# A mixing stage spread over four tile periods on each engine, joined to the scan before it and the feed-forward after it

## The edit

The stage barriers between scan, mixing and feed-forward are gone on all engines. The output projections of tiles 0 and 1 stand ahead of the last chunk's transposes, and the scaling of w_out's rows stands in the scan's last chunk. In the mixing stage the steps of a tile are put into four successive tile periods in each engine's program: product and squares of tile i, residual and second square of tile i-1, scaling and transposes of tile i-2, copies of a pair of tiles after that. Both roots are computed on GpSimd with an add, a multiply-add and a power, on one value per partition. The copies out of PSUM are made by pairs of tiles (256 columns) in two alternating sets of banks. A second buffer holds the product with the gain. The first gate and up matmuls stand between the transposes of tiles 12, 13 and 14, 15.

```diff
...
-        tt = MG1.alloc([D], F32)
+        tt0 = MG1.alloc([D], F32)
...
+        tt = [tt0, outs[2]]
...
+        def pool_outrstd(pool, i):
+            pool.wait_ge(*osq.at(i, 1))
+            pool.tensor_tensor(out=ssa[:, i, 2:3], in0=ssa[:, i, 0:1], in1=ssa[:, i, 1:2], op=ALU.add).then_inc(*ors.inc("sum", i))
+            pool.wait_ge(*ors.at("sum", i))
+            pool.tensor_scalar(out=ssa[:, i, 2:3], in0=ssa[:, i, 2:3], scalar1=1.0 / D, scalar2=EPS, op0=ALU.mult,
+                               op1=ALU.add).then_inc(*ors.inc("mean", i))
+            pool.wait_ge(*ors.at("mean", i))
+            pool.tensor_tensor(out=ssa[:, i, 3:4], in0=ssa[:, i, 2:3], in1=half_neg, op=ALU.pow).then_inc(*ors.inc("rstd", i))
+
+        def pool_ffnrstd(pool, i):
+            pool.wait_ge(*nsq.at(i))
+            pool.tensor_scalar(out=ssb[:, i, 1:2], in0=ssb[:, i, 0:1], scalar1=1.0 / D, scalar2=EPS, op0=ALU.mult,
+                               op1=ALU.add).then_inc(*nrs.inc("mean", i))
+            pool.wait_ge(*nrs.at("mean", i))
+            pool.tensor_tensor(out=ssb[:, i, 1:2], in0=ssb[:, i, 1:2], in1=half_neg, op=ALU.pow).then_inc(*nrs.inc("rstd", i))
+
+        def pool_mix(pool):
+            pool.dma_start(out=woutr, in_=woutr_d.rearrange("(k p) n -> p k n", p=128)).then_inc(*wor_ld.landed())
+            pool_gate_up(pool, 0)
+            for i in range(17):
+                if i < 16:
+                    pool_outrstd(pool, i)
+                if i > 0:
+                    pool_ffnrstd(pool, i - 1)
+                if i == 13:
+                    pool.wait_ge(*omm.at(10, 1))
+                    pool_gate_up(pool, 1)
...
-            pool.wait_ge(*stage.at("scan"))
-            pool.dma_start(out=woutr, in_=woutr_d.rearrange("(k p) n -> p k n", p=128)).then_inc(*wor_ld.landed())
-            pool_gate_up(pool, 0)
-            pool.wait_ge(*stage.at("mix"))
+            pool_mix(pool)
...
-            sp.wait_ge(*ynT.at(17))
-            sp_over(sp, "scan")
+            sp.wait_ge(*xpo.at(17, 3, 1))
             for i in range(16):
                 if i >= 2:
                     sp.wait_ge(*res.at(i - 2))
                 sp.dma_start(out=xt2[i % 2], in_=x_d[i * 128:(i + 1) * 128, :]).then_inc(*x2_ld[i % 2].landed(i))
-            sp.wait_ge(*h2_a.at(3, 6))
-            sp.wait_ge(*h2_a.at(3, 7 - 2))
-            sp.wait_ge(*h2_v.at(3, 7))
-            sp_over(sp, "mix")
...
-            for cc in range(2, NCH + 2):
+            for cc in range(2, NCH + 1):
...
+            if i >= 13:
+                pe.wait_ge(*ynT.at(i + 2))
...
+        def pe_ntr(pe, i):
+            pair = i // 2
+            pe.wait_ge(*ns.at(i))
+            if i % 2 == 0 and pair >= 2:
+                pe.wait_ge(*h2_a.at(pair - 2, 3))
+                pe.wait_ge(*h2_v.at(pair - 2, 7))
+            for j in range(8):
+                col = (j % 4) * 256 + (i % 2) * 128
+                ins = pe.transpose(out=PBH(4 + pair % 2 * 2 + j // 4)[:, col:col + 128], in_=xs2[i % 2][:, j * 128:(j + 1) * 128],
+                                   identity=ident)
+            ins.then_inc(*ntr.inc(i))
+
         def pe_mix(pe):
             pe_out(pe, 0)
             pe_out(pe, 1)
-            for i in range(16):
-                if i + 2 < 16:
-                    pe_out(pe, i + 2)
-                pe.wait_ge(*ns.at(i))
-                if i % 4 == 0 and i > 0:
-                    pe.wait_ge(*h2_a.at(i // 4 - 1, 5))
-                    pe.wait_ge(*h2_v.at(i // 4 - 1, 7))
-                for j in range(8):
-                    col = (j % 2) * 512 + (i % 4) * 128
-                    ins = pe.transpose(out=PBH(4 + j // 2)[:, col:col + 128], in_=xs2[i % 2][:, j * 128:(j + 1) * 128], identity=ident)
-                ins.then_inc(*ntr.inc(i))
+            pe.wait_ge(*ynT.at(16))
+            pe_ytr(pe, 17)
+            for i in range(1, 15):
+                pe_out(pe, i + 1)
+                if i >= 2:
+                    pe_ntr(pe, i - 2)
...
+            else:
+                pe.wait_ge(*omul.at(14 + tg, 1))
+                pe.wait_ge(*h2_a.at(2 * tg + 1, 3))
+                pe.wait_ge(*h2_v.at(2 * tg + 1, 7))
...
+                        pe_gate_up(pe, hh, fc, tg)
+                        if hh == 0 and fc == 0 and tg == 0:
+                            pe_ntr(pe, 13)
+                        elif hh == 0 and fc == 0:
+                            pe_ntr(pe, 14)
+                            pe_ntr(pe, 15)
+                if hh == 0:
+                    pe.wait_ge(*h2_a.at(7, 3))
+                    pe.wait_ge(*h2_v.at(7, 7))
                 pe_down(pe, hh, 0)
...
-        def act_rstd(act, out, ssum, width, done, *event):
-
-            act.activation(out=out, in_=ssum, func=AF.Ln, scale=1.0 / width, bias=epsb).then_inc(*done.inc("ln", *event))
-            act.wait_ge(*done.at("ln", *event))
-            act.activation(out=out, in_=out, func=AF.Exp, scale=-0.5).then_inc(*done.inc("rstd", *event))
...
-        def act_mix_r1(act, i):
-            act.wait_ge(*oss.at(i))
-            act_rstd(act, ssa[:, i, 3:4], ssa[:, i, 2:3], D, ors, i)
-
         def act_mix_s2(act, i):
             act.wait_ge(*res.at(i))
             if i > 0:
-                act.wait_ge(*nsq.at("sq", i - 1))
-            act.activation(out=junkg2, in_=xres[:, i, :], func=AF.Square, accum_out=ssb[:, i, 0:1]).then_inc(*nsq.inc("sq", i))
-            act.wait_ge(*nsq.at("sq", i))
-            act_rstd(act, ssb[:, i, 1:2], ssb[:, i, 0:1], D, nsq, i)
+                act.wait_ge(*nsq.at(i - 1))
+            act.activation(out=junkg2, in_=xres[:, i, :], func=AF.Square, accum_out=ssb[:, i, 0:1]).then_inc(*nsq.inc(i))
+
+        def act_h2(act, pair):
+            act.wait_ge(*ntr.at(2 * pair + 1))
+            for j in range(4):
+                act.activation(out=h2T[:, j, pair * 256:(pair + 1) * 256], in_=PBH(4 + pair % 2 * 2)[:, j * 256:(j + 1) * 256],
+                               func=AF.Identity, bias=sfcol[:, j, 0:1], scale=a2col[:, j, 0:1]).then_inc(*h2_a.inc(pair, j))
 
         def act_mix(act):
-            act_mix_s1(act, 0)
-            act_mix_r1(act, 0)
+            act_yn(act, 17)
             for i in range(16):
-                if i + 1 < 16:
-                    act_mix_s1(act, i + 1)
-                act_mix_s2(act, i)
-                if i + 1 < 16:
-                    act_mix_r1(act, i + 1)
-                if i % 4 == 3:
-                    g4 = i // 4
-                    act.wait_ge(*ntr.at(i))
-                    for j in (0, 1, 4, 5):
-                        c0 = (j % 2) * 512
-                        act.activation(out=h2T[:, j, g4 * 512:(g4 + 1) * 512], in_=PBH(4 + j // 2)[:, c0:c0 + 512], func=AF.Identity,
-                                       bias=sfcol[:, j, 0:1], scale=a2col[:, j, 0:1]).then_inc(*h2_a.inc(g4, j))
+                act_mix_s1(act, i)
+                if i == 1:
+                    act_ynT(act, 17)
+                if i > 0:
+                    act_mix_s2(act, i - 1)
+                if i >= 4 and i % 2 == 0:
+                    act_h2(act, i // 2 - 2)
...
+                        if hh == 0 and fc == 0 and tg == 0:
+                            act_mix_s2(act, 15)
+                            act_h2(act, 6)
+                        elif hh == 0 and fc == 0:
+                            act_h2(act, 7)
...
-                    dve_hfwd(dve, cc)
+                    if cc + 1 < NCH:
+                        dve_hfwd(dve, cc)
+                    else:
+                        dve_wout(dve, 0, 3)
...
+                if cc == NCH - 1:
+                    dve_wout(dve, 3, 6)
+
+        def dve_wout(dve, j0, j1):
+            dve.wait_ge(*wo_ld.at())
+            for j in range(j0, j1):
+                dve.tensor_scalar(out=wout[:, 2 + j, :], in0=wout[:, 2 + j, :], scalar1=gssd_col[:, j:j + 1], scalar2=None,
+                                  op0=ALU.mult).then_inc(*wo_s.inc(j))
+
+        def dve_omul(dve, i, nh):
+            bank = i % 2 * 2 + nh
+            half = slice(nh * 512, (nh + 1) * 512)
+            if i >= 2:
+                dve.wait_ge(*res.at(i - 2))
+            dve.wait_ge(*osq.at(i, nh))
+            dve.tensor_tensor(out=tt[i % 2][:, half], in0=PB(bank), in1=G1[:, half], op=ALU.mult).then_inc(*omul.inc(i, nh))
+
+        def dve_resid(dve, i):
             dve.wait_ge(*ors.at("rstd", i))
             dve.wait_ge(*omul.at(i, 1))
             dve.wait_ge(*x2_ld[i % 2].at(i))
-            dve.scalar_tensor_tensor(out=xres[:, i, :], in0=tt, scalar=ssa[:, i, 3:4], in1=xt2[i % 2], op0=ALU.mult,
+            dve.scalar_tensor_tensor(out=xres[:, i, :], in0=tt[i % 2], scalar=ssa[:, i, 3:4], in1=xt2[i % 2], op0=ALU.mult,
                                      op1=ALU.add).then_inc(*res.inc(i))
 
+        def dve_xs2(dve, i):
+            dve.wait_ge(*nrs.at("rstd", i))
+            if i >= 2:
+                dve.wait_ge(*ntr.at(i - 2))
```

(116 more changed lines are left out.)

## What the kernel has to compute

```python
hx = modulate(rms_norm(x, g_pre_mix[l]), sm_x, cm_x)
y_x, _, _ = ssd_bidir(xs_x, B_x, C_x, dt_x, ..., hf_c, hb_c, True)
x = x + gm_x * rms_norm(mixer_output(uf_x, z_x, xs_x, y_x, ...), g_post_mix[l])   # ... @ w_out, 1024 x 1024
hx2 = modulate(rms_norm(x, g_pre_ffn[l]), sf_x, cf_x)
x = x + gf_x * rms_norm(swiglu(hx2, w_gate[l], w_up[l], w_down[l]), g_post_ffn[l])
```

## Baseline

| what | us |
|---|---|
| time, median of 3 runs | 1244.05 |
| lowest and highest of them | 1239.24, 1247.23 |
| span of the profiled execution | 1235.8 |
| TensorE busy in the span | 1065.8 (86%) |
| TensorE busy in 655 to 761 us (mixing stage, 106 us) | 73.41 |
| ScalarE busy there | 64.19 |
| VectorE busy there | 60.86 |
| TensorE busy in 761 to 781 us (feed-forward begins, 20 us) | 19.31 |
| 8 transposes of a tile, at the granted clock of 1.0 | 0.62 |
| ScalarE's copy of 512 transposed columns, each of 16 | 0.776 |
| VectorE's copy of 512 transposed columns, each of 16 | 0.538 |
| VectorE's scaling of a tile by the second root, each of 16 | 0.747 |

### One profiled run, no edit

One profiled execution on the slowest core, in us unless ns is written; L12 is line 12 of the kernel. 1 busy time (PEld: TensorE's weight loads), 2 busy tenths in 40 slices (PEclk: granted clock), 3 DMA queues, 4 the chain that ended last, 5 costly groups with the idle time before them and its releaser, 6 DMA issues.

```text
span 1235.8 us, 18113 instructions; the slowest of 8 cores (1225.8 to 1235.8 us)
## 1 busy us (share of the span) xinstructions
PE 1065.8 (86%) x5853; PEld 532.5 (43%) x5853; DVE 502.9 (41%) x858; ACT 415.6 (34%) x811; POOL 281.1 (23%) x346
## 2 busy tenths in 40 slices
PE   1389999979995569999987766999999999999997
PEld 1244555534454335454543333444444444444443
DVE  3342325565544866565655653222211044222034
ACT  3252224423443535555554574111111021111021
POOL 5020000001101655555541000111202231122101
PEclk9999999989996555555558897999999999999999
DMA  9949265166610000000306323556645489679412
GB/s 211 159 111 138 19 147 56 13 93 86 88 48 18 9 1 2 1 1 2 69 1 137 94 77 52 68 69 79 78 64 76 55 138 177 85 103 133 56 35 119
DMA packets 101584, 91.70 MB, mean 74 GB/s; under 512 B 20632, under 2 KB 90904, under 8 KB 101368
## 3 DMA queue, kind: packets, MB, share of 16 engines
q0 software_dynamic: 90240, 55.63, 35.2%
q1 hardware_dynamic: 11256, 34.93, 8.9%
HBM read 137.39 MB, written 8.78 MB: 118 GB/s over the span
## 4 chain that ended last, share of the span: by engine, by line
PE 71%; DMA 9%; DVE 6%; ACT 6%; issue 5%; POOL 2%; DVEq 0%; ACTq 0%; POOLq 0%; SPq 0%
PE ps L1065 12%; PE ps L1072 12%; PE ps L1097 9%; PE ps L762 7%; DMA arena<-w_in 5%; DMA arena<-w_ada 4%; PE ps L788 4%; PE ps L748 3%; PE ps L937 3%; PE ps L1113 3%; PE ps L936 3%; PE ps L1031 3%; PE ps L962 2%; DVE arena L1580 1%; DVE arena L1587 1%
## 5 line engine op out<-in xcount | busy, mean ns | idle before, releaser
L1065 PE MATMUL ps<-arena 128*128 128x512 bf16 x704 | 168.0, 382 | 4.3 <-SPq L656 3.3
L1072 PE MATMUL ps<-arena 128*128 128x512 bf16 x704 | 166.6, 379 | 0.0
L762 PE MATMUL ps<-arena 128*128 128x512 bf16 (+3 forms) x664 | 143.0, 365 | 15.0 <-DMA arena<-w_in 12.0
L1721 DVE TENSOR_TENSOR arena<-arena,ps 128x512 bf16<-128x512 bf16 x88 | 60.5, 688 | 233.3 <-PE ps L1072 233.3
L1366 ACT ACTIVATE arena<-ps 128x512 bf16<-128x512 f32 x88 | 52.5, 597 | 243.8 <-PE ps L1065 243.8
L1097 PE MATMUL ps<-arena 128*128 128x512 bf16 x528 | 117.8, 383 | 4.1 <-DVE arena L1732 3.1
L1065 PEld LDWEIGHTS ps<-arena 128*128 128x128 bf16 x704 | 69.0, 98 | 88.6 <-issue 6.7
L1072 PEld LDWEIGHTS ps<-arena 128*128 128x128 bf16 x704 | 69.0, 98 | 83.6 <-issue 0.8
L762 PEld LDWEIGHTS ps<-arena 128*128 128x128 bf16 (+1 forms) x664 | 64.5, 99 | 82.6 <-issue 20.8
L1268 ACT ACTIVATE arena<-ps 128x384 bf16<-128x384 f32 x128 | 61.2, 492 | 88.9 <-PE ps L937 88.7
L1602 DVE TENSOR_TENSOR arena<-arena,ps 128x768 bf16<-128x768 bf16 x64 | 61.1, 954 | 73.8 <-ACT arena L1268 73.4
(11 more groups left out here) (184 smaller groups left out, 1478.3 us busy)
## 6 DMA issues: line engine op xcount, KB each, us to landing
arena<-x SPq DMA_DIRECT2D x32, 512.0 KB, 4.8
arena<-w_ada POOLq DMA_DIRECT2D x12, 1024.0 KB, 12.4
arena<-w_gate POOLq DMA_DIRECT2D x22, 512.0 KB, 6.9
arena<-w_up POOLq DMA_DIRECT2D x22, 512.0 KB, 8.9
arena<-w_down POOLq DMA_DIRECT2D x44, 256.0 KB, 5.1
out<-arena SPq DMA_DIRECT2D x16, 512.0 KB, 2.8
arena<-w_in POOLq DMA_DIRECT2D x16, 256.0 KB, 9.7
arena<-dftc SPq DMA_DIRECT2D x8, 256.0 KB, 5.5
```

Source lines behind the costliest of these rows:

```text
L762: ins = pe.matmul(PB(pa)[0:wc, 0:ntok], lhsT=w[:, k, 0:wc], rhs=rhs, start=(k == 0), stop=(k == 7))
L1065: ins = pe.matmul(PB(gb), lhsT=wgs[n % 2][:, k, fi * 128:(fi + 1) * 128], rhs=h2T[:, k, tok0:tok0 + 512], start=(k == 0), stop=(k == 7))
L1072: ins = pe.matmul(PB(ub), lhsT=wus[n % 2][:, k, fi * 128:(fi + 1) * 128], rhs=h2T[:, k, tok0:tok0 + 512], start=(k == 0), stop=(k == 7))
L1721: dve.tensor_tensor(out=hT[:, fc, tg * 512:(tg + 1) * 512], in0=sg[tg], in1=PB(1 if tg == 0 else 3), op=ALU.mult).then_inc(*hid.inc(hh, fc ...
```

## On the chip

Change in run time: -3.5%.

The changed kernel takes 1199.95 us (median of 4 runs, 1196.37 to 1201.74) against 1245.36 us of the kernel before on the same chip. The ratio is 0.9651, 95% interval 0.9619 to 0.9683, that is 40 to 47 us less.

The account below looks back on a forecast made before the run. No engine full; a 106 us chain of waits through ScalarE, VectorE and TensorE bounds the stage. Start at 646, 73 us for 14 tiles and 1.9 for transposes give 730.4 instead of 761.7, 31 us less: 1213 us, range 1201 to 1228.

Parts of the forecast that it names:

- The start: Border of scan and mixing stage: tile 0's projection at 646 instead of 655.4 us, with the scaling of w_out moved earlier.
- The period of a tile: Mixing stage: the loop between VectorE and ScalarE gives about 5.2 us a tile, 73 us over 14 tiles.
- The end: Border to the feed-forward: gate matmuls reached at about 728.5 us; three tiles' transposes inside the feed-forward add 1.9 us.
- periods to spare: Mixing stage: GpSimd's small operations were said to have whole tile periods of slack; no time was charged for them.
- The way to the other side: Whole mixing stage at 1.2 GHz: 8.2 us a tile, gate matmuls at 777, kernel about 1260 us; slower given 0.03.

## Review

### Why the prediction was right, and where its sum was short

**The main cause.** The spread order makes the gain, together with two things that only it lets pay. With the old order put back, which takes the interleaving at the end with it, and with the roots on GpSimd, the alternating banks and the early start kept, the kernel took 1242.6 us, the time of before (ratio to it 1.0026): the whole gain of 45 us was gone. Against a kernel that differs from that one in the order alone (1210.5 us, ratio 0.9767) the order is worth 32 us. The first to the last output matmul of the 16 tiles, in us, shows what order and roots do together:

| | roots on ScalarE | roots on GpSimd |
|---|---|---|
| old order, copies by four tiles | 94.1 | 92.3 |
| spread order, copies by four tiles | 82.55 | 68.25 (joined at both ends too) |
| old order, copies by pairs, start joined | not run | 104.25 |
| spread order, copies by pairs, joined | 85.8 | 70.8 |

(Joined means that the stage has no barrier to the scan ahead or the feed-forward behind and overlaps with them.) So with GpSimd's roots and copies by four the spread order takes 24 us off these tiles (the joins are in that too), and with copies by pairs 33. Some 9 us of the 32 would then come from copies by pairs doing badly in the old order, which is likely from the chain of waits but was not tested by itself. The order alone, in the kernel before, gained almost nothing either (0.9973, interval 0.9946 to 1.0000): it shortened the 16 tiles from 94.1 to 82.55 us, but it leaves the last tile's steps three periods behind the last output matmul, and the time from there to the first gate matmul grew from 12.3 to 19.4 us. Two parts remove what the order leaves. With ScalarE's roots put back in the changed kernel the 16 tiles took 85.8 us instead of 70.8 and the kernel 1216.8 us, since Ln and Exp then stand in the loop between ScalarE and VectorE (1.19 us a tile). With the last transposes put back ahead of the gate matmuls the time from the last output to the first gate matmul was 14.8 us instead of 0.85 and the kernel 1210.5 us. The roots moved alone, in the old order, made no measurable difference (0.9981, interval 0.9953 to 1.0009). Copies by four tiles from one set of banks in the changed kernel cost nothing (0.9647 against 0.9651).

So of the 41.3 us that the traces show between the two kernels, 23.3 lie in the 16 tiles (order and roots), 11.4 in the time from the last output to the first gate matmul (interleaving), 9.3 at the start (output matmuls begun under the last scan chunk), and 2.75 are given back in the feed-forward, which now holds three tiles' transposes.

**What bounds the stage.** The prediction said that no engine is full there and that the chain goes through ScalarE, VectorE and TensorE in turn. Right: ScalarE's and VectorE's instructions, with the same durations, fit into 70.8 instead of 94.1 us. TensorE's clock rose with it: the granted clock was 0.87 on the mean of the stage before and is 1.00 now, and one projection took 5.01 us in the chain of waits before, against 3.47 at full clock.

**The start.** Forecast 9.4 us earlier, measured 9.3. The forecast named the scaling of w_out as what releases it; in the trace it is the transposes of chunk 16, which end where the first output matmul begins.

**The period of a tile.** This is the term that was mis-sized: the sum had 5.2 us a tile and 73 us for the 14 tiles from the third on, and the trace has 62.6 us, 4.5 a tile (on core 3 the third tile's matmuls start at 658.0 and the last tile's end near 720.6). The loop was the right one: product, residual, second square, copies, square. Two things made its period too long. The square was entered with 0.80 us, the sum of its duration and that of the read of its sum, and takes 0.57 in the loop, since each of the two starts 0.12 us before the instruction ahead of it ends. VectorE's product then starts 0.1 us after the read (start, length, from the timelines of ScalarE and VectorE; the copy ahead ends at 683.94):

```profile
683.82 0.60 ACT L1357 ACTIVATE arena<-ps 128x512 bf16<-128x512 f32 x1
684.30 0.22 ACT L1357 ACTIVATION_READ_ACCUMULATOR arena<-ps 128x1 f32 x1
684.62 0.69 DVE L1705 TENSOR_TENSOR arena<-ps,arena 128x512 f32<-128x512 f32 x1 [1.26 <-ACT arena L1357]
```

And 0.3 us were added for waits: the two handovers cost 0.15 and 0.1 us, but the second square overlaps its read in the same way and the residual starts 0.1 us before the product ends. The whole loop comes out at 4.77 us: over 13 periods these 0.43 us are 5.6 us. The rest is in the ends. TensorE takes its lead first: tile 2's output matmuls started at 658.0 and tile 7's at 678.8, 4.17 us a tile, 3.0 us less than five periods. And the last tile costs its own 3.6 us, not a period (1.6 us). Together 10.2 us.

**The end.** The forecast let the gate matmuls follow directly on the last output matmul and charged 1.9 us for three tiles' transposes behind it. Measured: 0.85 us between, and 2.75 us more in the feed-forward. Left out was that TensorE waits for the scaling ahead of two of these three groups of transposes (core 3; 1718 is the scaling, 1066 the transposes):

```profile
726.06 0.61 PE L1066 MATMUL ps<-arena 128*128 128x128 bf16 x8 [1.41 <-DVE arena L1718]
...
731.86 0.61 PE L1066 MATMUL ps<-arena 128*128 128x128 bf16 x8 [1.15 <-DVE arena L1718]
```

From the first gate matmul to the start of the fifth group of eight matmuls there are 11.26 us now and 8.83 before: 1.8 us of transposes and 2.6 of waits came in, and 1.9 went, by which the first groups had been slower at a low clock. The chain to the last of these transposes passes GpSimd's roots from 723.59 to 728.26 us. The forecast gave those "periods to spare", which holds in the loop and not here.

**The way to the other side**, TensorE at 1.2 GHz through the whole stage, did not come: the granted clock was 0.71 from 650 to 655 us and 1.00 from there on. At 2.4 GHz 16 output matmuls, each with its weight load, take 3.47 us in the kernel before, 217 ns each. The Trainium skill, TensorE: Matmul & The Clock Gate, "Back-to-back issue gap", gives N/2.4 + 2.5 ns for a matmul by itself, 216 ns for 512 columns, and about 131 ns for a sustained stream of weight loads and matmuls of 512 columns; the trace agrees with the first figure, and in this stream not with the second.

**The sum.** Forecast 31 us less, and 1213 us; the traces show 41.3 and the runs 45 (40 to 47), at 1199.95 us, just below the stated range of 1201 to 1228. The direction and the loop were right; the 14 tiles from the third on were entered 10 us too long.

What stays open: the start's 9.3 us is read from the two traces and was not undone by itself, and order and roots together were not run without the joins. Their joint share is inferred from the runs that took away one of them. How much of the gain is TensorE's clock rather than shorter waits was not run apart either.

### What to carry to other kernels

Cost a chain of small steps between engines by its loop, not by busy shares: write down which instruction releases which around one period. An in-order program that finishes each item before it takes the next puts every step's latency into that loop; with the steps of successive items spread over the periods, only the steps that two engines exchange in one period stay in it. Then relieving the engine in that loop pays (1.19 us a tile here, and nothing measurable in the old order), even through a slower engine, and the price of the spread, a longer run-out at the end, has to be covered with other work.

### What the runs showed of the hardware

- A run-out is paid twice when TensorE stands still in it: with the last transposes ahead of the gate matmuls, TensorE was busy for 2.06 of 10 us, the granted clock fell to 0.62 and 0.53 in the 20 us around it, and 8 matmuls of 512 columns took 3.57 instead of 1.73 us at its end. With the interleaving the clock stayed at 1.00.
- A square with a sum on ScalarE is followed by a separate read of the sum (0.20 us), and VectorE's product, which reads only the bank, started 0.1 us after that read and not after the square (square 683.82 to 684.42, read to 684.52, product at 684.62). Consecutive ScalarE instructions overlap by about 0.1 us, so square and read cost 0.57 us in a full queue and 0.70 us from a standing start (656.22 to 656.92), not 0.80.
- GpSimd's power on one element a partition took 0.55 us while VectorE was idle or at its product, which reads PSUM, and 1.51 us where VectorE's residual, whose tensors all lie in SBUF, ran beside it (run with the roots alone: 686.62 and 687.60 us). The add took 0.19 us at the product and 1.11 beside the residual (679.76 us in the changed kernel, 0.05 us longer than the residual lasts). That VectorE's instruction holds GpSimd's up is inferred from these pairs. The first root took about 2.1 us in the changed kernel (means of 0.87, 0.25 and 1.00 for sum, mean and power) and stands in no piece of the loop that sets the pace.
